# Token-mixing layer on 8 cores: all key, value and receptance tiles in pair stages 0 to 4, a weight ring of 5, 25, 30 and 38 slots, gate sigmoids put off

## The chip, the cores and the metric

The kernel runs on 8 cores of one Trainium2 chip. Each core computes 64 of the 512 tokens by itself; all eight read the same weights, and nothing is exchanged. The metric is device time in microseconds of the slowest core. The chip's engines are named as in the profile: PE (TensorE), DVE (VectorE), ACT (ScalarE), POOL (GpSimd), SP (SyncE, which here only issues DMAs).

## The reference

One layer of a hybrid decoder, all in float32, with D = 2048 and 512 tokens:

```
h = rms_norm(x);  p = h @ w_in        # q, k_att, v_att, rw, gate_a, gate_b
r, k, v, dw, da, dg = token_shift_mix(rw)
y_attn = sliding_window_attention(q, k_att, v_att, sinks)
y_rwkv = rwkv7_time_mix(r, k, v, dw, da, dg, ...)      # 16 heads of 64
merged = sigmoid(gate_a) * (y_attn @ w_branch_attn) + sigmoid(gate_b) * (y_rwkv @ w_branch_rwkv)
x = x + merged @ w_out;  h = rms_norm(x)
x = x + (silu(h @ ffn_gate) * (h @ ffn_up)) @ ffn_down;  out = rms_norm(x)
```

The time mixing keeps a 64 x 64 state for each head. The kernel computes it in blocks of 128 tokens, for two heads (a pair) at a time, so there are 8 pairs of heads.

## The kernel before

**Weights.** Every weight matrix is cut into slots of 512 KB (128 partitions x 1024 floats), 470 in all, which SP loads in one fixed order into a ring of SBUF buffers called `raw`. A *tile* is a strip of output columns with its slots. Narrow tiles have 2 slots: `k`, `v` (and `low`) are multiplied with all 512 tokens, in 16 steps of three float32r matmuls each (lines 1272 to 1274), and need the token matrix `H` and the split buffers `whi` and `wlo`; `r` is multiplied with 66 tokens (line 1267). Wide tiles (512 output columns for the core's 64 tokens, line 1257) need none of these: `gate` 0 to 7 with 8 slots each, `ba` 0 to 3 (attention branch) with 4, `bp` 0 to 3 (time mixing branch, pairs 0 to 5) with 3, `bb` (pairs 6 and 7) with 1, then `out` with 8, and the feed-forward tiles `fg`, `fu`, `fd`.

**Stages.** After a start (norm, attention) come pair stages 0 to 7 and a stage "end". In pair stage p each engine runs the blocks of pair p: token-major copies ("tok"), products of keys ("gram"), an 8 x 8 base inverse ("spread", "base": DVE works through 7 small steps and writes `Y` at line 1172), and four levels of block inversion (PE product at line 1566, ACT copy to `W1`, PE product at line 1592, DVE copy to `Y`). Between them stand the four steps of the recurrence of pair p - 1 (`chain_step`, `chain_end`), and the preparation of pair p + 1 (`prep_...`: decay, key norm, exponentials). The stage "end" holds the recurrence of pair 7, and its last write of `y_rwkv` releases `bb`. Lines of this kind are short and wait for each other from engine to engine.

**Fill.** Into these gaps PE gets the products of the weight tiles. `PHASES` says which tiles belong to which stage, `WOVEN` in which order their slots come, and `Fill` deals a stage's steps out by fixed shares (the place "base" gets 3.0, a chain place 0.7 or 0.9). The fill is part of the program order of every engine; nothing is decided at run time. Before, pair stage p holds v of pair p + 1, one gate tile, k and r of pair p + 2, 14 slots in all; stage 6 holds v7, gate 6 and gate 7; stage 7 holds ba 0 to 3 and bp 0; the end holds bp 1 to 3.

**Ring.** Up to slot `LATE_SLOT` (the first of gate 6, slot 126 of the order) the ring has 6 buffers. Behind the last narrow slot, which PE has done inside stage 6, `whi`, `wlo` and `H` are free, and the ring grows to 31 buffers over them; the last of these lie over preparation buffers, so SP waits there for the end of stage 6 (lines 589 to 592). SP takes its loads and waits strictly in order:

```
if RAW_AT[n] == RAW_RING and RAW_USE[n] == 0:
    sp.wait_ge(slot_done, LATE_SLOT)
```

**Gates.** The sum of a gate tile is turned to channel-major by PE, and ACT writes its sigmoid at once (line 650). ACT holds one table of functions at a time, and the change from one to another is an instruction of its own in the trace (ACT_TABLE_LOAD).

## Time and profile before

| | |
|---|---|
| median of 3 runs | 1099.39 us (1098.46 to 1100.16) |
| the profiled execution's own time | 1107.71 us |
| its span, slowest core | 1105.0 us (the others 1097.4 to 1103.1) |
| PE busy | 906.4 us, 82% of the span |
| DVE, ACT, POOL busy | 38%, 22%, 9% |
| DMA | 255.31 MB, mean 231 GB/s |
| chain that ended last | PE 48%, DMA 40%, DVE 6% |

The profiled execution carries the cost of profiling, so only differences of its numbers are set against the median. The mean shares hide that the program has two halves of different kind; the rows by stretch further down show them apart. Times are those of core 0, the slowest; a pair stage is told from the next by the matmuls of line 1497, which come once in each.

### The profile page before, as it was taken

The numbers are of one execution on the slowest core, as the hardware profiler recorded it, in microseconds if no ns is written. First come the engines' busy times: TensorE is split into PE (matmuls) and PEld (weight loads), VectorE is DVE, ScalarE is ACT, GpSimd is POOL, SyncE is SP. The second block draws the span as 40 slices with busy tenths as digits, with TensorE's granted clock in tenths as the row PEclk, the third lists the DMA queues.
The fourth block names the chain that finished last, engine by engine and source line by source line (L and its number), as shares of the span: only waits on it lengthen the run. The fifth ranks groups of instructions, "written<-read, shape, count | busy, mean of one in ns | idle before, by whom it ended". The sixth has DMA issues, their size and how long they took to land.

```text
span 1105.0 us, 17792 instructions; the slowest of 8 cores (1097.4 to 1105.0 us)
## 1 busy us (share of the span) xinstructions
PE 906.4 (82%) x7566; PEld 459.0 (42%) x7566; DVE 419.8 (38%) x772; ACT 239.3 (22%) x462; POOL 100.2 (9%) x50
## 2 busy tenths in 40 slices
PE   2698799999999999999989897666766667667675
PEld 1383576757576666657544431111111111111112
DVE  6930377667675867667656321000000000000002
ACT  6311323243343424243322301000000000000010
POOL 5400320111110211111000000000000000000000
PEclk9899899999999999999999999999999999999998
DMA  8358534434243434244499999999999999999993
GB/s 260 98 180 247 179 133 141 135 113 147 88 147 115 160 115 149 90 141 135 130 332 324 325 320 333 328 328 322 333 329 317 333 328 328 330 327 332 314 340 114
DMA packets 72382, 255.31 MB, mean 231 GB/s; under 512 B 8304, under 2 KB 9584, under 8 KB 72304
## 3 DMA queue, kind: packets, MB, share of 16 engines
q1 hardware_dynamic: 72304, 254.19, 71.2%
q8 instruction: 59, 0.97, 0.4%
q14 instruction: 19, 0.16, 0.1%
HBM read 253.63 MB, written 0.52 MB: 230 GB/s over the span
## 4 chain that ended last, share of the span: by engine, by line
PE 48%; DMA 40%; DVE 6%; ACT 2%; DVEq 1%; issue 1%; POOL 0%; SPq 0%; ACTq 0%
DMA raw<-w_slots 40%; PE bank L1257 10%; PE bank L1272 7%; PE bank L1274 5%; PE bank L1273 5%; PE bank L1267 3%; PE bank L1566 2%; PE bank L1592 2%; DVE H L1015 1%; DVEq L846 1%; PE bank L1292 1%; PE bank L1452 1%; PE bank L1441 1%; PE bank L1556 1%; PE bank L1342 1%
## 5 line engine op out<-in xcount | busy, mean ns | idle before, releaser
L1257 PE MATMUL bank<-raw,H 128*64 128x512 f32 x704 | 189.8, 616 | 85.5 <-DMA raw<-w_slots 82.5
L1272 PE MATMUL bank<-H,whi 128*128 128x512 f32 x272 | 127.2, 468 | 30.4 <-DVE wlo L851 13.6
L1257 PEld LDWEIGHTS bank<-raw,H 128*64 128x64 f32 x704 | 35.5, 134 | 229.6 <-DMA raw<-w_slots 192.4
L1250 PE MATMUL bank<-raw,G 128*64 128x512 f32 x352 | 94.9, 616 | 42.1 <-DMA raw<-w_slots 41.4
L615 POOL TENSOR_TENSOR wlo<-raw,whi 128x1024 fp32r<-128x1024 f32 x32 | 79.0, 2473 | 396.7 <-ACT whi L622 396.7
L1273 PE MATMUL bank<-H,whi 128*128 128x512 f32 x272 | 109.3, 402 | 0.0
L1274 PE MATMUL bank<-H,wlo 128*128 128x512 f32 x272 | 109.2, 402 | 0.0
L622 ACT ACTIVATE token_major<-bank 128x512 f32<-128x512 f32 x38 | 22.7, 597 | 386.6 <-PE bank L1257 386.6
L927 DVE TENSOR_TENSOR gate_n<-bank,rstd 128x256 f32<-128x256 f32 x11 | 4.7, 425 | 234.5 <-PE bank L1292 234.4
L1257 PE MATMUL bank<-raw,H_own 128*64 128x512 f32 x320 | 80.8, 617 | 6.0 <-DMA raw<-w_slots 6.0
L1272 PEld LDWEIGHTS bank<-H,whi 128*128 128x128 f32 x272 | 52.4, 193 | 56.7 <-issue 20.7
L1250 PEld LDWEIGHTS bank<-raw,G 128*64 128x64 f32 x352 | 17.7, 134 | 111.6 <-DMA raw<-w_slots 95.0
L1274 PEld LDWEIGHTS bank<-H,wlo 128*128 128x128 f32 x272 | 52.5, 193 | 12.4
L931 DVE TENSOR_TENSOR hid<-bank,rstd 128x256 f32<-128x256 f32 x11 | 4.7, 425 | 136.3 <-PE bank L1292 136.3
L1273 PEld LDWEIGHTS bank<-H,whi 128*128 128x128 f32 x272 | 53.1, 195 | 6.9 <-issue 1.4
L1292 PEld LDWEIGHTS bank<-cst,token_major 128*64 128x64 f32 x768 | 29.3, 139 | 30.3 <-issue 17.6
L622 ACT ACTIVATE whi<-raw 128x1024 fp32r<-128x1024 f32 x34 | 35.6, 1051 | 17.9 <-DMA raw<-w_slots 10.0
L1257 PEld LDWEIGHTS bank<-raw,H_own 128*64 128x64 f32 x320 | 19.0, 138 | 44.4 <-issue 29.0
L1292 PE MATMUL bank<-cst,token_major 128*64 128x64 f32 x768 | 31.7, 226 | 6.8 <-ACT token_major L622 6.8
L622 ACT ACTIVATE W<-bank 64x256 f32<-64x256 f32 (+2 forms) x56 | 22.8, 408 | 56.1 <-PE bank L1566 42.1
L1085 DVE STREAM_TRANSPOSE Yt<-Y 128x1024 f32<-128x1024 f32 x24 | 29.9, 1245 | 2.9
L1257 PE MATMUL bank<-raw,M 128*64 128x512 f32 x128 | 28.8, 595 | 2.0 <-DMA raw<-w_slots 1.9
(243 smaller groups left out, 1131.2 us busy)
## 6 DMA issues: line engine op xcount, KB each, us to landing
raw<-w_slots SPq DMA_DIRECT2D x470, 512.0 KB, 18.9
X<-xT SPq DMA_DIRECT2D x8, 512.0 KB, 13.0
ups<-w_ups SPq DMA_DIRECT2D x8, 192.0 KB, 7.5
cst<-consts SPq DMA_DIRECT2D x1, 512.0 KB, 13.8
resid<-x_own SPq DMA_DIRECT2D x1, 512.0 KB, 19.7
out<-final SPq DMA_DIRECT2D x2, 256.0 KB, 2.2
mask_stage<-mask_f SPq DMA_DIRECT2D x1, 224.0 KB, 2.7
att_const<-att_cst SPq DMA_DIRECT2D x1, 104.0 KB, 3.5
```

The source lines that it names most:

```text
L615: G.tensor_tensor(wlo[part][:], raw[RAW_AT[SPLIT_SLOTS[i]]][:], whi[part][:].bitcast(f32), SUB).then_inc(lo_pool, 1)
L622: return A.activation(dst, src, ACT.Copy, scale=scale)
L1085: V.transpose(Yt[:].rearrange("p u n -> p (u n)"), Y[:].rearrange("p u n -> p (u n)")).then_inc(yt_turned, 1)
L1250: return PE.matmul(down_acc[c][heads[e], :], G2[t.index % 2][:, k, :], columns, start=t.index == 0 and k < 2, stop=t.index == NF - 1 and k ...
L1257: return PE.matmul(dense[BANK[s.tile]][heads[k_at % 2], :], tokens, columns, start=k_at < 2, stop=k_at >= t.slots * WM_K - 2)
L1267: done = PE.matmul(bank[half, 0:t.width], raw[RAW_AT[s.slot]][:, at:at + P][:, half], tokens[:, s.k, :], start=s.tile_start, stop=s.tile_end)
L1272: PE.matmul(bank[:], hi, H[:, s.k, 0, :], start=s.tile_start, stop=False)
L1273: PE.matmul(bank[:], hi, H[:, s.k, 1, :], start=False, stop=False)
L1274: return PE.matmul(bank[:], lo, H[:, s.k, 0, :], start=False, stop=s.tile_end)
L1292: done = PE.matmul(sum_out(s)[half, i * OWN:(i + 1) * OWN], token_major[s % 2][:, i * P:(i + 1) * P][:, half], stacked, start=True, stop=True)
L1566: done = PE.matmul(bank[diag, u * QUARTER:(u + 1) * QUARTER] .rearrange("p (g n) -> p g n", n=1 << level), Ln[diag, u, diag], second_halve ...
L1592: done = PE.matmul(bank[diag, u * QUARTER:(u + 1) * QUARTER], Yt[diag, u, diag], W1[diag, u, 0:QUARTER], start=True, stop=True)
```

## The change

**Tiles.** A table now says what stands in each pair stage and in which order. The three tiles v6, v7 and k7 and the small r7 move out of stages 5 and 6 and one of their like is added to each of stages 1, 3 and 4 (stage 4 takes r7 as well). Stage 5 holds gates 5 and 6, stage 6 gate 7, ba 0 and ba 1, stage 7 ba 2, ba 3 and bp 0; the end is as before. More buffers of `v` (3) and `r` (4) hold what is now made ahead.

**Steps.** From stage 5 to the end a wide step is half as long: 256 columns instead of 512, so that the fill can be dealt out more finely.

**Ring.** It has 5 buffers at first, 25 from the first slot of stage 5 (slot 118) on, 30 from 25 slots behind the first slot of stage 7, 38 from 30 slots behind the first slot of the end. SP waits at each growth for what lies in the memory: all narrow slots done; the end of stage 6 (`prep_ready` and `gateup_read` of pair 7); the last level of stage 7 (`level_ready`). The decay and gate weights of pair 7 get a buffer of their own (`last_ups`).

**ACT.** Gate sums are copied as they are, and their sigmoids follow in the next pair stage behind the sigmoids of `prep_decay` and `prep_iclr`. The root of the key norm moves from behind the first level to right behind `chain_end`, which ends with a root too; on PE the product that it needs (`prep_norm`) moves ahead of the first level.

```diff
+RINGS = (5, 25, 30, 38)
+PAIR_TILES = ["v1 g0 k2 r2", "v2 g1 k3 v3 r3", "v4 g2 k4 r4", "v5 g3 k5 k6 r5", "v6 g4 v7 k7 r6 r7",
+              "g5 g6", "g7 a0 a1", "a2 a3 b0", "b1 b2 b3"]
+PAIR_WEAVE = ["01101112111233", "0110111211123344", "01101112111233", "0110111211123344", "011011121112334455",
+              "", "", ""]
+OPEN_PAIR = 5
-LATE_SLOT = FIRST_SLOT[TILE_AT["gate", 6]]
+LATE_SLOT = SLOT_AT[STREAM[OPEN_PAIR][0]]
+GROWTH = [LATE_SLOT + RINGS[0], SLOT_AT[STREAM[PAIRS - 1][0]] + RINGS[1], SLOT_AT[STREAM["end"][0]] + RINGS[2]]
+        parts = 2 if t.wide and phase in HALF_STEPS else 1
+        cost = 950.0 / parts if t.wide else {T_SEQ: 700.0, KEYS: 330.0, SHIFTED: 125.0}[t.width]
...
+    waiting = collections.deque(range(RINGS[0]))
     for n in range(N_SLOTS):
-        b = n % short if n < start else (n - start + start % short) % long
+        if n in GROWTH:
+            stage = GROWTH.index(n)
+            waiting.extendleft(reversed(range(RINGS[stage], RINGS[stage + 1])))
+        b = waiting.popleft()
+        waiting.append(b)
...
-                if RAW_AT[n] == raw_over_prep and RAW_USE[n] == 0:
+                    sp.dma_start(last_ups[:], w_ups[PAIRS - 1]).then_inc(last_ups_loaded, 16)
+                if RAW_AT[n] == over_shape and RAW_USE[n] == 0:
 
                     sp.wait_ge(shaped, len(SHAPED))
-                    sp.wait_ge(bonus_read, PAIRS)
+                if RAW_AT[n] == RINGS[1] and RAW_USE[n] == 0:
+
                     sp.wait_ge(prep_ready, PAIRS)
                     sp.wait_ge(gateup_read, PAIRS)
-                if n - RAW_RING_LATE == BB_SLOT:
+                if RAW_AT[n] == RINGS[2] and RAW_USE[n] == 0:
+
+                    sp.wait_ge(bonus_read, PAIRS)
+                    sp.wait_ge(level_ready, PAIRS * (LEVELS - BASE_LEVELS))
+                    sp.wait_ge(y_fin, PAIRS - 1)
+                if RAW_BEFORE[n] == BB_SLOT:
...
+            def open_gates():
+
+                for j in unopened:
+                    A.activation(gate_at(j), gate_at(j), ACT.Sigmoid).then_inc(gate_ready, 1)
+                unopened.clear()
...
                     prep_iclr(p + 1)
+                open_gates()
...
                 fill("base")
+                if more:
+                    prep_root(p + 1)
...
                     if level == BASE_LEVELS and more:
-                        prep_root(p + 1)
                         prep_exps(p + 1)
```

On PE, the end of pair stage 4 before: the last steps of k6, the last level product (`W`, `Yt`), the two slots of r6, the bonus product, and the first products of stage 5.

```order
L1274 MATMUL bank<-H,wlo_73 128x512
L1582 MATMUL bank<-W_113,Yt 64x64 x8
L1267 MATMUL bank<-H_own,raw_62 64x66 x16
L1267 MATMUL bank<-H_own,raw_63 64x66 x16
L1365 MATMUL bank<-bonus_in,cst 64x64 x2
L1494 MATMUL bank<-cst,bvec 128x128 x3
```

The same place now, where k7 ends and r6 and r7 follow:

```order
L1322 MATMUL bank<-H,wlo_72 128x512
L1315 MATMUL bank<-H_own,raw_62 64x66 x14
L1636 MATMUL bank<-W_100,Yt 64x64 x8
L1315 MATMUL bank<-H_own,raw_62 64x66 x2
L1315 MATMUL bank<-H_own,raw_58 64x66 x16
L1315 MATMUL bank<-H_own,raw_59 64x66 x16
L1315 MATMUL bank<-H_own,raw_60 64x66 x16
L1419 MATMUL bank<-bonus_in,cst 64x64 x2
L1548 MATMUL bank<-cst,bvec 128x128 x3
```

The last narrow slot, to which the growth of the ring is tied, now stands at the end of stage 4, right ahead of the bonus product.

On PE in stage 5, before: from the product of `chain_end` (`ysq`) over the fill to the first level product (`Y`, `Ln`) and the product for the key norm (`kap`).

```order
L1482 MATMUL bank<-ysq,cst 64x64 x2
L1272 MATMUL bank<-H,whi_71 128x512
L1273 MATMUL bank<-H,whi_71 128x512
L1274 MATMUL bank<-H,wlo_73 128x512
L1257 MATMUL bank<-raw_62,H_own 64x512 x2
L1257 MATMUL bank<-raw_63,H_own 64x512 x2
L1257 MATMUL bank<-raw_58,H_own 64x512 x2
L1566 MATMUL bank<-Y_109,Ln 64x32 x16
L1351 MATMUL bank<-kap,cst 128x512
```

The same place now:

```order
L1536 MATMUL bank<-ysq,cst 64x64 x2
L1304 MATMUL bank<-raw_159,H_own 64x256 x2
L1304 MATMUL bank<-raw_160,H_own 64x256 x4
L1405 MATMUL bank<-kap,cst 128x512
L1622 MATMUL bank<-Y_109,Ln 64x32 x16
L1304 MATMUL bank<-raw_161,H_own 64x256 x4
```

One narrow step and three wide slots have become one half and one whole wide slot, and the product for the key norm (`kap`) stands ahead of the level product.

On SP, the place where the ring grows, before:

```order
L546 DMA raw4_62<-w_slots 128x1024
L546 DMA raw5_63<-w_slots 128x1024
L546 DMA raw6_156<-w_slots 128x1024
L546 DMA raw7_157<-w_slots 128x1024
L546 DMA raw8_158<-w_slots 128x1024
```

and now:

```order
L571 DMA raw0_58<-w_slots 128x1024
L571 DMA raw1_59<-w_slots 128x1024
L571 DMA raw2_60<-w_slots 128x1024
L611 DMA last_ups_157<-w_ups 128x384
L571 DMA raw5_158<-w_slots 128x1024
L571 DMA raw6_159<-w_slots 128x1024
```

The first load into new memory is the 7th of the wide slots before and the 6th now, and the load of `last_ups` stands ahead of it.

## Rows read from the trace of the kernel before

**Rows 1.** Page, part 2: the span in 40 slices.
```profile
GB/s 260 98 180 247 179 133 141 135 113 147 88 147 115 160 115 149 90 141 135 130 332 324 325 320 333 328 328 322 333 329 317 333 328 328 330 327 332 314 340 114
```

**Rows 2.** By stretch: length, busy of PE, PEld, DVE, ACT, POOL; clock, DMA.
```profile
451.30:511.00 59.70, 58.87 (x628) 39.09 (x627) 40.66 (x75) 22.32 (x44) 12.18 (x5) 1.00 0.38 128
...
538.80:570.90 32.10, 29.14 (x348) 15.00 (x347) 21.09 (x37) 10.37 (x21) 0.00 (x0) 0.95 0.97 305
570.90:612.00 41.10, 38.04 (x534) 22.32 (x534) 22.28 (x53) 12.04 (x29) 0.00 (x0) 1.00 1.00 324
...
541.00:1085.00 544.00, 405.72 (x2742) 124.91 (x2739) 73.36 (x162) 53.95 (x111) 0.00 (x0) 1.00 0.99 326
...
1080.00:1105.00 25.00, 13.10 (x68) 5.76 (x66) 8.08 (x13) 2.48 (x5) 0.00 (x0) 0.85 0.25 88
```

**Rows 3.** Timeline of SP from 536 us: start, length, engine, line, count.
```profile
538.75 19.23 SPq L546 DMA_DIRECT2D raw<-w_slots  x20
```

**Rows 4.** Page, part 6: the weight loads, KB each, us to landing.
```profile
raw<-w_slots SPq DMA_DIRECT2D x470, 512.0 KB, 18.9
```

**Rows 5.** Timeline of PE: line 1497 opens stages 5, 6 and 7.
```profile
451.31 0.83 PE L1497 MATMUL bank<-cst,vbuf 128*128 128x128 f32 x6
...
511.04 0.72 PE L1497 MATMUL bank<-cst,vbuf 128*128 128x128 f32 x5
...
570.91 0.72 PE L1497 MATMUL bank<-cst,vbuf 128*128 128x128 f32 x5
```

**Rows 6.** Timeline of PE: inside a narrow step; the two slots of an r tile; two wide slots.
```profile
400.93 0.39 PE L1272 MATMUL bank<-H,whi 128*128 128x512 f32 x1
401.16 0.40 PE L1273 MATMUL bank<-H,whi 128*128 128x512 f32 x1
...
508.19 2.09 PE L1267 MATMUL bank<-H_own,raw 128*64 128x66 f32 x64
...
542.63 1.94 PE L1257 MATMUL bank<-raw,H_own 128*64 128x512 f32 x8
```

**Rows 7.** PE waits from 0 to 160 us: engine, line, releaser, total, times, longest.
```profile
PE bank L1257 <- DMA raw<-w_slots: 6.0, 9, 1.3
```

**Rows 8.** SP waits from 511 to 640 us, same columns.
```profile
SPq L591 <- DVE bonus L1002: 7.9, 1, 7.9
```

**Rows 9.** Timeline of DVE in stages 6 and 7.
```profile
532.19 1.23 DVE L1172 TENSOR_TENSOR Y<-inverse,cst 128x1024 f32<-128x1024 f32 x1
...
546.66 1.25 DVE L1085 STREAM_TRANSPOSE Yt<-Y 128x1024 f32<-128x1024 f32 x1
...
552.51 1.25 DVE L1085 STREAM_TRANSPOSE Yt<-Y 128x1024 f32<-128x1024 f32 x1
...
559.38 0.69 DVE L986 SCALAR_TENSOR_TENSOR zn_qown<-zn_qown,bvec 128x512 f32<-128x512 f32 x1
...
566.80 0.68 DVE L1202 COPY Y<-bank 64x512 f32<-64x512 f32 x1 [4.23 <-PE bank L1582]
...
589.01 1.23 DVE L1172 TENSOR_TENSOR Y<-inverse,cst 128x1024 f32<-128x1024 f32 x1
```

**Rows 10.** Timeline of PE: first level product of stage 6, first and second of stage 7.
```profile
540.52 1.12 PE L1566 MATMUL bank<-Y,Ln 64*64 64x32 f32 x32
...
593.46 1.12 PE L1566 MATMUL bank<-Y,Ln 64*64 64x32 f32 x32
...
598.11 1.01 PEld L1566 LDWEIGHTS bank<-Y,Ln 64*64 64x64 f32 x32 [0.88 <-DVEq L1203]
```

**Rows 11.** Timeline of ACT in stage 7.
```profile
585.02 0.28 ACT L622 ACTIVATE utok<-bank 128x128 f32<-128x128 f32 x1 [0.55 <-PE bank L1452]
...
587.70 0.28 ACT L622 ACTIVATE rhs<-bank 128x128 f32<-128x128 f32 x1 [2.40 <-PE bank L1445]
...
591.44 1.28 ACT L779 ACT_TABLE_LOAD   x1
592.73 0.31 ACT L779 ACTIVATE ynorm<-bank,eps 128x64 f32<-128x64 f32 x1
```

207 lines of the change are left out of this document (112 added, 95 removed).

## The prediction

> **What bounds the kernel now.** I read the page's slices first [rows 1]. Up to slice 19 the DMA engines move 80 to 260 GB/s, from slice 20 (552 us) to slice 38 they move 314 to 344 without a gap. So there are two programs one behind the other: a first one in which something else is the limit, and a second one that is a plain stream of weights. The busy times by stretch tell what limits the first: in stage 5 PE is busy for 58.87 of 59.70 us, at clock 1.00 and with DMA at 0.38; from 541 to 1085 us DMA is at 0.99 and 326 GB/s while PE is busy for 406 of 544 [rows 2]. The stream begins at 538.75 us, when SP issues 20 loads at once [rows 3]: that is the moment at which the last narrow slot of v7 is done and the ring grows. A slot of 512 KB [rows 4] takes 524288 B / 326 GB/s = 1.608 us. The stream ends at about 1085.1: from 1080 on 25 us x 88 GB/s = 2.2 MB are moved, 0.5 of them the output, and 1.7 MB are 5.1 us of stream [rows 2]. Behind it lie 19.9 us of last products and norm, which the change leaves alone.
>
> So the time is: the moment from which the stream runs unbroken, plus its slots, plus 19.9. A faster or slower engine before that counts only by that moment, and later PE, DVE and ACT count for nothing as long as the ring keeps SP free to load.
>
> **How far ahead the stream can begin.** Stage 5 begins at 451.3 us [rows 5]. The stages before it get three narrow tiles and r7 more. The matmuls of a narrow step start 0.23 us apart [rows 6], so a step is 0.70 and a tile of 16 steps 11.2: three are 33.6. Two r slots take 1.9 (508.19 to the next product at 510.1) [rows 6]. PE stands still for 0.8 us in a stage [rows 2], and more fill covers some of it: -1.0 over four stages, between 0 and -3. Every added step needs its split weights; POOL is busy for 12 of 60 us and will be for about 17 of 71, ACT for 22: they hide beside PE. The ring of 5 instead of 6 can only hurt where PE waits for a load now, in the start, 6.0 us in 9 waits [rows 7]; one buffer less is at most one slot, 1.6 us, for a burst of loads. I take +1.0, between 0 and 6. Stage 5 then begins, and the last narrow slot is done, at 451.3 + 33.6 + 1.9 - 1.0 + 1.0 = 486.8 us, 52 us ahead of 538.75. The stream has 8 slots more to carry (gate 5), 352 instead of 344, and finds about one of them loaded instead of six: 13 x 1.608 = 21 us given back. With no other limit that is 31 us.
>
> **What limits it then.** PE's work ahead of the end of stage 7 is the same, only in another order, and the stream cannot be further ahead of PE than the ring is long. Counting slots from the first of gate 5 as 0: stage 7 begins with slot 32, the end with slot 43. The second growth is at slot 32 + 25 = 57 and waits for the end of stage 6; the third is at slot 43 + 30 = 73 and waits for the last level of stage 7; slot 90 waits for the end of the recurrence. The stream would like slot 73 at 486.8 + 73 x 1.608 = 604. So I need the length of stages 5, 6 and 7.
>
> *Stage 6*, 59.9 us now (511.04 to 570.91 [rows 5]). (a) From its start to the write of `Y`: 21.2 us in stage 6 (532.19), 18.1 in stage 7 (589.01 - 570.91), where the fill is as thin (19 slots, against 16 in future stage 6) [rows 5, 9]. I take 18.1. (b) From there to the first level product: 8.3 us in stage 6, 4.5 in stage 7 [rows 9, 10]. The fill is as thin as in stage 7, but ACT has decay, iclr, the square and now the sigmoids of the gates ahead of the chain's last copy, and PE the key norm product: 5.4, between 4.0 and 6.2. (c) The levels. The first as in stage 7, 4.65 us (593.46 to 598.11) [rows 10]. The second and third are set by DVE with its preparation in between: 5.3 (546.66 to 552.51 less half a microsecond of idling) and 6.9 (552.51 to 559.38). The fourth is 8.1 us (559.38 to 567.48), 4.23 of them waiting for PE and its fill [rows 9]; with that thinned it is 4.6. Then 3.4 us to the next stage, of which one half slot goes: 2.9. Together 24.4. Sum (a) to (c): 47.9 us. *Stage 5* is the same with one sum less to turn: 47.4. *Stage 7*, 41.7 us now up to its last level write, has no preparation and is a chain of short waits already: 8 slots less give 0.4 in (b) and 1.5 over four levels: 39.8. That makes 135.1 us for the three, where they take 59.7 + 59.9 + 41.7 = 161.3 now, and where 35.5 us of PE work has gone. Bounds: below, PE's own work, 59.7 - 24.3 + 8.1 = 43.5 for stage 5, 45 for stage 6 and 38 for stage 7 (four levels of 4.4 behind 18.1 and 4.0): 126.5. Above, what they take now: 161.3.
>
> A half step costs half of a wide slot's 0.93 us (1.86 for two to the next product [rows 6]) or up to 0.93; the trace has none. I take the half, because behind it PE waits for DVE anyway.
>
> The sigmoids of ACT stand ahead of the recurrence's last `rhs` now. In stage 7 they need a table load of their own. Between `utok` and `rhs` ACT has 587.70 - 585.30 = 2.4 us; the load takes 1.28 and the next instruction begins 0.01 behind it [rows 11], so that 1.28 + 0.38 for a sigmoid fit in. In the other stages the number of loads stays at three. The Trainium skill, page "ScalarE: Activation LUTs", section "What ACT_TABLE_LOAD costs", counts a drain to every change of table and some 2.66 us in all. By that page the load would not fit and stage 7 would end about 0.7 us later. The row speaks for the smaller figure.
>
> **The sum.** The last level of stage 7 ends at 486.8 + 135.1 = 621.9. From there slots 73 to 351 and the residual's 512 KB, 280 x 1.608 = 450.2 us, with 1.6 for one slot still held back by the last fill and 2.0 until the first has landed: the stream ends at 1075.7, the span at 1095.6, where it is 1105.0. The end of the recurrence follows about 19 us later, at 641, slot 90 is wanted at 649: no gap. The profiled execution took 1107.71 and the median is 1099.39, so I set the difference, -9.4 us, against the median: **1090 us**. By the same formula the change breaks even when the last level ends at 631.3, that is when the three stages take 144.5 us.
>
> **Rivals.**
>
> *1. The stages don't shrink (slower).* Stages 5 to 7 are ping-pong between PE, ACT and DVE, and what is taken out of the fill comes back as waiting. For it: in stage 6 PE idles for 5.5 us although it holds 26 us of fill, and in stage 7 DVE is busy for 22.3 of 41.1 us and PE waits as well [rows 2]. Against it: in stage 5 PE does not idle, so its fill was on the path. If they keep their 161.3 us, the last level ends at 648.1 and the time is 1116; from 144.5 us on it is slower than now. The clock can add to it: from 538.8 to 570.9 us it is 0.95, which is 3.2 us at 1.2 GHz, while PE stood still for 3 of 32 us; in stage 7, with 3 of 41 us idle, it is 1.00 [rows 2]. One such fall in each of the three stages would be 1.6 us each, 1095 us together with my forecast. The Trainium skill, page "TensorE: Matmul & The Clock Gate", section "HAM oscillation — how this bites in real kernels", says that waits between bursts of matmuls bring the array back to half rate, again and again; by it thinner fill is dangerous, and the fall in stage 6 agrees.
>
> *2. The ring is long enough.* Then 1099.4 - 31 = 1068. It needs the last level of stage 7 at 604, so 117 us for three stages, under the bound of 126.5. Against it speaks also that SP waited 7.9 us for the end of stage 6 at its growth before [rows 8], without a gap only because 20 loads were queued.
>
> *3. The first part gets longer than its work.* With 5 buffers a burst of gate slots beside two narrow tiles starves PE. Each microsecond goes through whole; at 6 us for the start and 1 for each of five stages the time is 1090 + 10 = 1100, no change. For it: only the waits of the start [rows 7]; against it DMA at 0.38 to 0.40 in these stages [rows 2].
>
> **Chances.** Forecast, three stages in 126 to 142 us, 1081 to 1097: 0.74. Rival 1: 0.16. Rival 2: 0.04. Rival 3: 0.06. No change means within 0.2%, about 2.2 us, which is what a measurement of this kernel can tell. Faster 0.76, the same 0.09, slower 0.15. For the time, 1077 to 1103: the lower end takes some of the way to rival 2, the upper end three stages in 148 us.
>
> **What would show it.** Right: stage 5 begins at 485 to 489 us; 20 loads are issued at once there; SP waits for stage 7's last level and DMA falls below 0.9 in the 15 us ahead of it, and nowhere later; stages 5, 6 and 7 take about 47, 48 and 40 us; the last part, from that level to the end, is 474 us. Wrong: a start of stage 5 behind 495, a stage over 52 us, a clock under 0.95 in stages 5 to 7, or a gap in the stream behind 650 us.

## The result: 18 us slower, and the profile after

The changed kernel takes 1117.91 us (median; 1113.14 to 1117.91 in the runs compared), the kernel before 1099.39. The ratio is 1.0154, 95% interval 1.0123 to 1.0185. I forecast 1090 and gave slower a chance of 0.15: the forecast was wrong, and the time lies outside its range.

In the profiled execution cores 4 to 7 were disturbed (1100.7 to 1131.3 us), so I read core 0, whose span is 1112.3 us where it was 1105.0. The stages by stretch (length, busy of PE, PEld, DVE, ACT, POOL; granted clock, DMA share, GB/s), in the form of [rows 2]:

```profile
215.60:290.20 74.60, 70.20 (x676) 49.22 (x675) 42.88 (x81) 23.34 (x46) 15.16 (x6) 0.98 0.35 118
290.20:350.50 60.30, 59.17 (x628) 39.03 (x627) 40.53 (x79) 21.59 (x44) 9.62 (x4) 1.00 0.38 127
350.50:426.70 76.20, 71.80 (x676) 50.34 (x675) 42.87 (x80) 23.34 (x46) 15.13 (x6) 0.96 0.34 114
426.70:501.30 74.60, 71.07 (x740) 50.16 (x739) 43.88 (x86) 22.53 (x45) 12.11 (x5) 1.00 0.37 120
501.30:555.60 54.30, 48.05 (x580) 31.67 (x579) 33.45 (x71) 18.92 (x42) 0.00 (x0) 0.83 0.99 321
555.60:609.10 53.50, 45.71 (x596) 30.77 (x595) 33.68 (x71) 19.20 (x43) 0.00 (x0) 0.88 0.71 219
609.10:650.20 41.10, 36.40 (x516) 25.16 (x514) 22.11 (x51) 12.39 (x29) 0.00 (x0) 0.87 0.59 198
650.20:1090.00 439.80, 336.54 (x1908) 96.18 (x1906) 31.66 (x75) 31.54 (x62) 0.00 (x0) 0.98 0.99 330
```

These are stages 1 to 7 and the part behind them. The stream runs again from two microseconds behind 650.2 us on and is then unbroken, as forecast. What is late is that moment: 650.2 where I had 621.9. Ahead of it DMA stands at 0.71 and 0.59 in stages 6 and 7, as SP waits for PE to give ring buffers back (from 501 to 662 us; total, times, longest):

```profile
SPq L571 <- PE bank L1304: 101.0, 38, 9.5
```

So the loss lies wholly ahead of the last level of stage 7, in two parts:

| | forecast | core 0 | difference |
|---|---|---|---|
| stage 5 begins | 486.8 | 501.3 | +14.5 |
| stages 5, 6, 7 | 47.4 + 47.9 + 39.8 = 135.1 | 54.3 + 53.5 + 41.1 = 148.9 | +13.8 |
| last level of stage 7 ends | 621.9 | 650.2 | +28.3 |
| from there to the end | 473.7 | 462.1 | -11.6 |
| span | 1095.6 | 1112.3 | +16.7 |

Core 0 is among the late ones. On cores 1 and 3 the last level ends at 640.8 and 644.8 us, and stages 5, 6 and 7 take 143.3 and 144.1 us. The difference is in stage 6 (53.5 us on cores 0 and 2, 50.5 to 50.6 on the other six) and in stage 7 (41.1 against 39.2 to 39.3).

Three of the four signs that I had named for "wrong" came: a start of stage 5 behind 495, stages over 52 us, and a clock under 0.95 in all of stages 5 to 7. There is no gap in the stream behind its restart.

What PE waits for in stage 1, core 0 (engine, line, releaser; total, times, longest); stage 3 has the same three:

```profile
PE bank L1320 <- POOL wlo L647: 1.7, 1, 1.7
PE bank L1608 <- DVEq L1249: 1.5, 1, 1.5
PE bank L1506 <- ACT rhs L654: 1.0, 1, 1.0
```

In stage 5 (the first three) and in stage 6 (the others):

```profile
PE bank L1646 <- ACT W L654: 1.9, 1, 1.9
PE bank L1506 <- ACT rhs L654: 1.8, 2, 1.4
PE bank L1340 <- ACT token_major L654: 0.8, 1, 0.8
...
PE bank L1608 <- DVEq L1249: 2.7, 1, 2.7
PE bank L1506 <- ACT rhs L654: 2.4, 3, 1.7
PE bank L1646 <- ACT W L654: 1.4, 1, 1.4
```

Two of these can be followed to their cause. ACT in stage 5 (start, length, engine, line, what; idle before and its releaser):

```profile
529.11 0.39 ACT L654 ACTIVATE gate_b<-bank 128x256 f32<-128x256 f32 x1 [2.79 <-PE bank L1340]
529.51 1.28 ACT L729 ACT_TABLE_LOAD   x1
530.80 0.63 ACT L729 ACTIVATE grow<-csum 128x512 f32<-128x512 f32 x1
...
532.10 0.75 ACT L654 ACTIVATE W<-bank 64x256 f32<-64x256 f32 x2
```

The copy of a gate sum, which belongs to the fill, waits 2.79 us for PE. The exponentials of the next pair with their table load stand behind it, and `W`, for which PE's level product waits, behind both. `W` comes at 532.1, and PE goes on after 1.87 us:

```profile
532.99 1.76 PE L1646 MATMUL bank<-W,Yt 64*64 64x32 f32 x32 [1.87 <-ACT W L654]
```

DVE in stage 1:

```profile
268.78 0.69 DVE L917 TENSOR_TENSOR proj<-bank,rstd 128x512 f32<-128x512 f32 x1
269.57 1.96 DVE L926 TENSOR_TENSOR kbuf<-proj 128x512 f32<-128x512 f32 x1
...
272.97 3.35 DVE L1024 RECIPROCAL bvec<-bvec 128x512 f32<-128x512 f32 x1
276.39 0.75 DVE L1026 SCALAR_TENSOR_TENSOR bvec<-kbuf,cp,bvec 128x512 f32<-128x512 f32 x1
277.22 0.85 DVE L1246 COPY Y<-bank 32x256 f32<-32x256 f32 x2
```

DVE shapes the key tile, then does the key norm of the next pair with its reciprocal, and only then copies the third level to `Y`. PE's last level waits for that copy.

### The profile page after: what moved, and what is told of

Read it like the earlier page. It is cut to its first block, busy times and chain, and to the rows that moved or that the text cites. A ratio compares the mean times of both kernels' runs of the same rounds, so it can differ in the third digit from the quotient of the medians.

```text
span 1131.3 us, 18228 instructions; the slowest of 8 cores (1100.7 to 1131.3 us)
## 1 busy us (share of the span) xinstructions
PE 946.4 (84%) x7774; PEld 512.3 (45%) x7774; DVE 417.1 (37%) x772; ACT 241.3 (21%) x470; POOL 100.7 (9%) x50
## 4 chain that ended last, share of the span: by engine, by line
PE 51%; DMA 33%; DVE 8%; ACT 3%; DVEq 2%; issue 1%; POOL 1%; SPq 0%; ACTq 0%
DMA raw<-w_slots 33%; PE bank L1304 12%; PE bank L1320 7%; PE bank L1321 5%; PE bank L1322 5%; PE bank L1315 4%; PE bank L1646 1%; PE bank L1340 1%; PE bank L1622 1%; DVEq L890 1%; DVE H L1061 1%; PE bank L1612 1%; POOL wlo L647 1%; PE bank L1636 1%; DVE bvec L1024 1%
## 5 line engine op out<-in xcount | busy, mean ns | idle before, releaser
L1304 PE MATMUL bank<-raw,H 128*64 128x512 f32 x704 | 183.3, 612 | 67.5 <-DMA raw<-w_slots 65.3
L1320 PE MATMUL bank<-H,whi 128*128 128x512 f32 x272 | 130.7, 481 | 32.2 <-DVE wlo L895 12.6
L1304 PEld LDWEIGHTS bank<-raw,H 128*64 128x64 f32 x704 | 38.1, 135 | 202.5 <-DMA raw<-w_slots 162.7
L1321 PE MATMUL bank<-H,whi 128*128 128x512 f32 x272 | 117.4, 431 | 0.0
L1322 PE MATMUL bank<-H,wlo 128*128 128x512 f32 x272 | 116.3, 428 | 0.0
L1304 PE MATMUL bank<-raw,H_own 128*64 128x512 f32 (+1 forms) x416 | 93.7, 559 | 2.6 <-DMA raw<-w_slots 2.6
L1320 PEld LDWEIGHTS bank<-H,whi 128*128 128x128 f32 x272 | 57.5, 211 | 62.4 <-issue 23.6
L1297 PEld LDWEIGHTS bank<-raw,G 128*64 128x64 f32 x352 | 18.5, 137 | 106.2 <-DMA raw<-w_slots 88.8
L1322 PEld LDWEIGHTS bank<-H,wlo 128*128 128x128 f32 x272 | 58.1, 214 | 13.4
L1321 PEld LDWEIGHTS bank<-H,whi 128*128 128x128 f32 x272 | 58.4, 215 | 8.7 <-issue 0.8
L1340 PEld LDWEIGHTS bank<-cst,token_major 128*64 128x64 f32 x768 | 30.8, 145 | 31.3 <-issue 17.2
L1304 PEld LDWEIGHTS bank<-raw,H_own 128*64 128x64 f32 x416 | 26.7, 151 | 32.4 <-issue 18.0
L1239 DVE COPY_PREDICATED Y<-masks,bank 64x256 f32<-64x256 uint8 x32 | 13.9, 433 | 53.9 <-PE bank L1646 53.4
L654 ACT ACTIVATE W<-bank 64x256 f32<-64x256 f32 (+2 forms) x56 | 22.8, 407 | 40.8 <-PE bank L1617 18.7
## 6 DMA issues: line engine op xcount, KB each, us to landing
resid<-x_own SPq DMA_DIRECT2D x1, 512.0 KB, 18.1
```

The source lines that it names most:

```text
L654: return A.activation(dst, src, ACT.Copy, scale=scale)
L1239: V.copy_predicated(second_halves(Y[heads[h], :, heads[h]], level), level_mask(level, h).unsqueeze(1).to_broadcast([HALF, UNITS, QUARTER]) ...
L1297: return PE.matmul(down_acc[c][heads[e], :], G2[t.index % 2][:, k, :], columns, start=t.index == 0 and k < 2, stop=t.index == NF - 1 and k ...
L1304: return PE.matmul(dense[BANK[s.tile]][heads[k_at % 2], part], tokens, columns, start=k_at < 2 and s.columns[0] == 0, stop=k_at >= t.slots ...
L1320: PE.matmul(bank[:], hi, H[:, s.k, 0, :], start=s.tile_start, stop=False)
L1321: PE.matmul(bank[:], hi, H[:, s.k, 1, :], start=False, stop=False)
```

## The experiments

Each row of this table is core 0 of the profiled execution of one kernel: the lengths of the eight stages, from one stage's first product to the next one's, and the end of the last level of stage 7. As the time is that of the slowest core, the next column gives this end over cores 0 to 3. The ratio is to the kernel before, timed on the same chip.

| kernel | stages 0 to 4 | 5 | 6 | 7 | last level | cores 0 to 3 | ratio (95%) |
|---|---|---|---|---|---|---|---|
| before | 53.4 59.7 59.7 59.7 59.7 | 59.7 | 59.9 | 41.7 | 612.6 | 609.9-612.7 | 1 |
| changed | 56.4 74.6 60.3 76.2 74.6 | 54.3 | 53.5 | 41.1 | 650.2 | 640.8-650.2 | 1.0154 (1.0123-1.0185) |
| e1 whole steps | 56.6 74.7 60.2 76.3 74.6 | 54.3 | 52.8 | 41.7 | 651.0 | 648.6-658.3 | 1.0169 (1.0135-1.0204) |
| e2 ACT as before | 53.8 74.8 59.7 74.0 73.0 | 55.4 | 52.5 | 38.7 | 637.9 | 637.9-653.1 | 1.0157 (1.0127-1.0186) |
| e3 ACT's part alone | 53.4 60.2 60.3 60.2 60.2 | 60.3 | 60.1 | 41.8 | 615.5 | 615.5-622.8 | 1.0042 (1.0027-1.0057) |
| e4 exponentials first | 53.7 78.3 60.3 79.8 80.1 | 51.4 | 50.1 | 38.7 | 650.1 | 650.1-655.7 | 1.0200 (1.0177-1.0222) |
| e5 ring opens at stage 6 | 57.3 59.7 59.7 59.7 59.7 | 65.7 | 50.9 | 40.8 | 615.2 | 606.9-615.2 | 0.9981 (0.9970-0.9993) |
| e6 waits filled | 57.6 76.1 60.4 76.1 74.7 | 57.6 | 50.7 | 45.0 | 659.1 | 646.2-659.1 | 1.0223 (1.0205-1.0241) |
| e7 exponentials first, late | 56.2 73.1 60.2 73.0 76.1 | 51.4 | 49.8 | 39.0 | 635.3 | 635.3-644.5 | 1.0164 (1.0108-1.0219) |
| e8 key norm behind | 56.7 74.6 62.3 75.2 76.7 | 55.2 | 48.0 | 39.9 | 649.9 | 644.0-651.2 | 1.0171 (1.0147-1.0195) |
| e9 thinner fill | 57.2 76.1 60.3 76.2 74.6 | 53.6 | 52.5 | 41.7 | 654.2 | 645.4-654.2 | 1.0354 (1.0335-1.0374) |
| e10 two gates forward | 69.2 71.8 59.8 59.7 59.7 | 65.7 | 55.9 | 40.8 | 639.7 | 639.7-646.1 | 1.0085 (1.0053-1.0118) |
| e11 one gate forward | 67.3 59.7 59.7 59.7 59.8 | 65.7 | 50.8 | 38.3 | 618.2 | 618.2-628.6 | 1.0014 (0.9998-1.0030) |
| e12 both orders | 56.3 76.1 60.3 76.3 74.6 | 46.2 | 48.3 | 40.6 | 634.8 | 629.5-638.7 | 1.0045 (1.0028-1.0062) |
| e13 and ACT old, early | 53.8 76.6 59.7 76.6 73.0 | 45.3 | 52.6 | 40.9 | 638.4 | 629.7-638.4 | 1.0022 (1.0010-1.0034) |
| e14 and gate 4 later | 57.2 76.6 59.7 76.6 69.9 | 49.3 | 47.6 | 41.4 | 636.9 | 629.6-636.9 | 1.0025 (1.0015-1.0036) |

**e1: the half steps.**

```diff
-HALF_STEPS = [*range(OPEN_PAIR, PAIRS), "end"]
+HALF_STEPS = []
```

> The changed kernel with whole wide steps of 512 columns again in stages 5 to 7 and the end (HALF_STEPS empty), nothing else. Theory A (the loss is PE standing still for ACT in stages 5 to 7 and the clock falling behind it, whatever the grain of the fill): stages 5, 6, 7 stay at 53, 51, 39 us within 2 and the time within 4 us of the changed kernel's 1117. Theory B (the half steps cost PE time of their own: twice the weight loads and 0.13 us of start each): stage 5 and 6 shrink by 4 us each, less clock at half rate, time 1108 or under.

On core 0 nothing moved: 54.3, 52.8 and 41.7 us, and the intervals of the ratios overlap. The half steps neither cost nor give anything that these runs tell.

**e2 and e3: ACT's part.** e2 undoes it in the changed kernel, e3 adds it alone to the kernel before. The main lines of e2 (the places of the root, of `prep_norm` and of the sigmoids go back as well):

```diff
-                    copy(gate_at(j), sum_tiles(s)).then_inc(sum_read[s % 2], 1)
-                    unopened.append(j)
+                    A.activation(gate_at(j), sum_tiles(s), ACT.Sigmoid).then_inc(sum_read[s % 2], 1)
```

> The changed kernel with ACT's part undone: sigmoid of a gate at once, the root behind the first level and PE's key norm product behind the first level product, as in the kernel before; tiles, ring and half steps stay. Theory A (the gate sum's copy, put ahead of the exponentials and the second level's W, and the sigmoids ahead of rhs, are what PE waits for): the waits for rhs fall by 0.4 us a stage, but the gate sum still stands ahead of the exponentials, so stage 5 stays over 51 and the time falls by 0 to 4 us. Rival (the new ACT order is the main loss): stages 5 and 6 at 47 to 49 us, time 1105 or under.

> The kernel before with ACT's part alone: gate sums copied and their sigmoids put off to the next stage's sigmoids, root and key norm product ahead of the first level. Theory A: PE is full in stages 0 to 5, the put-off sigmoids delay one rhs a stage by 0.4 us: 0 to +3 us against before. Rival (ACT's order alone loses what the change loses): +8 us or more. A gain would be 1 to 3 us, from one wait less at the last level.

e3 is the clear one: stages 1 to 5 of the kernel before grow by 0.5 to 0.6 us each, and the ratio is 1.0042, or 4.6 us, a little more than theory A's 3. Undone in the changed kernel it takes 0.6 us out of stage 2 and 1.6 out of stage 4, and stage 5 gets 1.1 longer. The 2.2 us less in stage 3 are not to be trusted: over the cores this stage is 73.9 to 76.7 us in e2 and 73.1 to 76.3 in the changed kernel. The time stays the same, so ACT's part is not the main cause.

**e4 and e7: the exponentials ahead of the first level's fill on ACT**, in all stages and in stages 5 and 6 alone.

```diff
+                    if level == BASE_LEVELS and more and p >= OPEN_PAIR:    # e4: every p
+                        prep_exps(p + 1)
                     fill("level_a", level - BASE_LEVELS)
                     fill("level_b", level - BASE_LEVELS)
-                    if level == BASE_LEVELS and more:
+                    if level == BASE_LEVELS and more and p < OPEN_PAIR:    # e4: no p
                         prep_exps(p + 1)
```

> The changed kernel with one move on ACT: the exponentials of the next pair stand ahead of the fill of the first level, so that the gate sum's copy no longer stands ahead of them. Theory A: the wait of 1.9 us for W at the second level of stage 5 goes, and with it the fall of the clock from 529 to 546 us; stage 5 at 47 to 49 us, last level 5 us earlier, time 5 to 9 us less than the changed kernel (1108 to 1113). Rival (the clock falls because PE's work is thin, not by that one wait): the fall comes at another place, stage 5 stays over 51 us and the time within 3 us of 1117.

> The changed kernel, with the exponentials of the next pair ahead of the first level's fill on ACT in stages 5 and 6 alone (an earlier run had them there in every stage). In the changed kernel the copy of a gate sum stands ahead of them in stage 5, waits 2.8 us for PE, and the first level's W waits behind both; PE stands still for 1.9 us and the clock is at half for 17 us from there. Theory A (this order on ACT makes the overrun of stage 5): stage 5 takes 50.5 to 52.5 us where it took 53.6, stages 0 to 4 are those of the changed kernel, the last level of stage 7 ends 3 to 4 us earlier, ratio 1.011 to 1.013. Theory B (another wait of the same kind takes its place): stage 5 stays at 53 to 55, ratio 1.015.

In both, stage 5 falls from 54.3 to 51.4 us on core 0 (50.1 to 50.4 on cores 1 to 5 of e7, where the changed kernel has 53.4 to 54.3). That is between what the two theories of e4 wanted, and what theory A of e7 did. In e4 it was lost again in the stages with narrow tiles, where the splits of the weights (`whi`, and `wlo` after it) come behind the exponentials on ACT. PE's wait for `wlo` in stage 1 of e4, where it was 1.7:

```profile
PE bank L1320 <- POOL wlo L647: 3.9, 2, 2.2
```

e7 does not have that, its last level ends at 635.3 to 645.1 on cores 0 to 5, and yet its ratio is no better, with a wide interval. In the profiled execution cores 6 and 7 were late, at a lower clock, and the time is that of the slowest core. Core 6, stages 5 to 7 by stretch:

```profile
498.10:553.00 54.90, 49.43 (x580) 32.52 (x579) 33.43 (x71) 19.02 (x42) 0.00 (x0) 0.74 1.00 339
553.00:606.00 53.00, 47.82 (x596) 31.71 (x595) 33.65 (x71) 19.06 (x43) 0.00 (x0) 0.79 0.62 193
606.00:648.60 42.60, 39.52 (x516) 27.13 (x514) 22.09 (x51) 12.50 (x29) 0.00 (x0) 0.75 0.61 192
```

and core 0 of the same execution:

```profile
495.10:546.50 51.40, 43.85 (x580) 28.94 (x579) 33.40 (x71) 18.99 (x42) 0.00 (x0) 0.91 0.99 346
546.50:596.30 49.80, 42.63 (x597) 28.21 (x595) 33.66 (x71) 19.08 (x43) 0.00 (x0) 0.95 0.74 219
596.30:635.30 39.00, 34.30 (x516) 23.46 (x514) 22.14 (x51) 12.54 (x29) 0.00 (x0) 0.93 0.66 212
```

With the same instructions, a mean clock of 0.74 to 0.79 instead of 0.91 to 0.95 costs 3.5, 3.2 and 3.6 us a stage. That is a price for the clock in thin stages: a rate lower by a fifth costs 6 to 9%.

**e6: PE kept busy at its longest waits**, by products that compute nothing of use.

```diff
+            def warm(bank, n):
+                for _ in range(n):
+                    PE.matmul(bank[:, 0:P], ident, ones, start=True, stop=True, skip_group_check=True)
...
                 fill("chain_a", t)
+                if OPEN_PAIR <= q + 1 < PAIRS and t == NB - 1:
+                    pe.wait_ge(gram_read, (q + 2) * GRAMS)
+                    warm(R[1], 8)
...
+                    if p >= OPEN_PAIR and level == LEVELS - 1:
+                        warm(R[2], 12)
...
+                    if p >= OPEN_PAIR and level == BASE_LEVELS:
+                        warm(R[3], 9)
                     pe.wait_ge(w1_read, at + 1)
```

> The changed kernel with products that compute nothing of use (128x128, about 0.14 us each) on PE at the three places of stages 5, 6 and 7 where it waits longest: 8 ahead of the last rhs of stages 5 and 6, 9 ahead of the first level's W, 12 ahead of the last level's transpose. No wait is taken away. Theory A1 (the clock falls because PE stands still there, and the fall is what makes stages 5 to 7 longer than forecast): the clock stays whole or falls for 3.4 us at most a stage, where it was at half for 17, 7 to 14 and 10 to 14 us, the three stages take 136 to 140 us together in place of 143 to 149, and the ratio to the kernel before falls from 1.015 to 1.005 to 1.010. Theory A2 (the waits themselves are the length; what PE does in half clock is hidden beside them): the clock recovers but the stages stay at 143 to 149, or grow by the products' own time, ratio 1.014 to 1.022.

Stage 6, where it worked best:

```profile
563.40:614.10 50.70, 47.28 (x655) 33.49 (x654) 33.67 (x71) 19.11 (x43) 0.00 (x0) 1.00 0.62 198
```

The clock is whole for the stage, PE busy for 47.28 of 50.70 us, and it still takes 50.7 on all eight cores, where the changed kernel takes 53.5 at clock 0.88 and 50.6 at 0.93 (core 1). So the fall of the clock costs core 0 at most 2.8 us of this stage and core 1 nothing, and something else keeps the stage at 50. The products took 0.25 us each, 2.05 for the first 8, in place of the 0.14 expected. Stages 5 and 7 got longer by them, and in stage 5 the clock did not recover (0.88), so that e6 speaks for stage 6 alone. There theory A1 fails: the fall is at most half of the 5.6 us over the forecast on core 0, and none of the 2.7 on core 1.

**e8: the key norm behind the third level's copy on DVE**, in all stages.

```diff
-                        (prep_sums, prep_key, prep_norm, prep_decayed)[level - BASE_LEVELS](p + 1)
+                        (prep_sums, prep_key, lambda p: None, prep_decayed)[level - BASE_LEVELS](p + 1)
...
                     V.drain().then_inc(level_ready, 1)
+                    if more and level == BASE_LEVELS + 2:
+                        prep_norm(p + 1)
```

> The changed kernel, with DVE's key norm (three instructions with the reciprocal, 4.5 us) behind the copy of the third level to Y in place of ahead of it, in all stages. In the changed kernel PE's last level waits for this copy: 1.5 us in stage 1, 1.8 in stage 3, 2.7 in stage 6. Theory A (DVE's order there sets the wait): these waits go, stages 1 and 3 get 1 to 1.8 us shorter each, stage 6 2 to 2.7, the clock falls in stages 1 and 3 go too, ratio 1.009 to 1.012. Theory B (DVE's work is merely moved to a place where the next stage waits for it, its prep_ready): a new wait of PE for DVE at the start of the next stage or at the last level of 2 to 5 us, ratio 1.015 to 1.03.

Theory A held in stage 6 alone. This stage falls from 53.5 to 48.0 us at clock 0.99, and set against e6 with its whole clock it is 50.7 to 48.0: 2.7 us, which is the wait that is gone. What came for it is this:

```profile
PE bank L1421 <- DVEq L1041: 1.2, 1, 1.2
...
PE bank L1550 <- DVEq L1043: 0.5, 1, 0.5
```

In the thick stages theory B held. In stage 1 the wait of 1.5 us for `Y` is gone and this one has come, further on, so that the stage keeps its 74.6 us:

```profile
PE bank L1564 <- DVE bonus L1048: 2.0, 1, 2.0
```

Stage 2, where PE had not waited for `Y`, grows from 60.3 to 62.3, and stage 4 by 2.1. An order that is right for a thin stage was wrong for a thick one here.

**e9: fill thinner still.** Stage 6 with gate 7 alone (8 slots for 16), stage 7 with ba 0 alone (4 for 11).

```diff
-              "g5 g6", "g7 a0 a1", "a2 a3 b0", "b1 b2 b3"]
+              "g5 g6", "g7", "a0", "a1 a2 a3 b0 b1 b2 b3"]
```

> The changed kernel with the fill of stages 6 and 7 thinned once more: stage 6 holds gate 7 alone (8 slots in place of 16), stage 7 ba 0 alone (4 in place of 11), the end the rest. Stage 5 is the control. Theory A (a floor: these stages are as long as the chain from engine to engine through pair p, and fill below it costs and gives nothing): stage 6 stays at 49 to 51 us and stage 7 at 38 to 40, however thin their fill. Theory B (fill is still on the path, and the forecast of 0.6 to 0.9 us for each slot taken out holds): stage 6 falls by 5 to 7 us to 44 to 46, stage 7 by 4 to 6 to 33 to 36. The time says little here, as 15 slots more stand behind the last level: by theory A the last part grows and the ratio is 1.01 to 1.03.

Stages 6 and 7 on core 4, by stretch:

```profile
552.00:601.40 49.40, 40.46 (x499) 27.95 (x499) 32.97 (x69) 17.74 (x41) 0.00 (x0) 0.78 0.44 130
601.40:640.70 39.30, 31.88 (x442) 23.70 (x442) 21.25 (x49) 12.08 (x28) 0.00 (x0) 0.76 0.36 122
```

Stage 6 is 48.9 to 52.5 us over the cores, stage 7 39.3 to 42.3. Eight and seven slots less take out 1.7 us at the best (50.6 to 48.9 on core 1) in stage 6, where theory B wanted 5 to 7, and nothing in stage 7. The lower clock, 0.71 to 0.83 in stage 6, may hide some of it. With 24 slots (e5), 20 (e11), 16 (e7) and 8 (e9) stage 6 is 50.9, 50.8, 49.8 and 48.9 to 52.5, though e5 and e11 have ACT's old order and e7 its own. So in all these orders a stage with preparation stands at about 50 us whatever its fill, which looks like a floor.

**e5, e10, e11: where the ring opens.** In e5 the tiles are those of the kernel before but for v7 in stage 5 and gate 5 in stage 6; ACT works as before, and the steps are half from stage 6 on.

```diff
+PAIR_TILES = ["v1 g0 k2 r2", "v2 g1 k3 r3", "v3 g2 k4 r4", "v4 g3 k5 r5", "v5 g4 k6 r6",
+              "v6 k7 v7 r7", "g5 g6 g7", "a0 a1 a2 a3 b0", "b1 b2 b3"]
+OPEN_PAIR = 6
```

> The tiles of the kernel before, but for one exchange: v7 stands in stage 5 and gate 5 in stage 6, and the ring of 5, 25, 30 and 38 buffers grows with the first slot of stage 6. ACT works as in the kernel before, steps are half from stage 6 on. Every stage keeps a thick fill: stage 5 has one narrow tile more and one gate less (59.7 + 11.2 - 7.4 = 63.5 us), stage 6 24 wide slots (22.3 us of fill where it had 26.1), stage 7 is as before. Theory A (the loss comes from stages whose fill is too thin, with waits and a halved clock in them): no stage loses, at most one fall of the clock of 3.4 us in stage 6, the last level of stage 7 ends within 3 us of where it ends in the kernel before (611 to 615), the stream begins 24 us earlier with 8 slots more (12.9 us), and the time is 8 to 12 us below the kernel before: ratio 0.989 to 0.993. Theory B (the new ring, its growth or the loads ahead of time cost by themselves, whatever the fill): the time is at or above the kernel before, ratio 1.00 to 1.01.

e5 beats both kernels, by little: 0.9981 (0.9970 to 0.9993), the medians being 2.7 us apart. Its stages 5 to 7:

```profile
457.80:523.50 65.70, 62.32 (x628) 45.64 (x627) 44.93 (x85) 18.92 (x40) 9.62 (x4) 1.00 0.20 65
523.50:574.40 50.90, 46.40 (x661) 31.66 (x660) 33.75 (x72) 23.30 (x46) 0.00 (x0) 1.00 0.99 320
574.40:615.20 40.80, 39.64 (x612) 27.06 (x610) 22.92 (x53) 12.00 (x29) 0.00 (x0) 1.00 1.00 333
```

The clock is whole, the last level ends at 615.2 (612.6 before) and the ring opens at 523.5 where it was 538.75: 15.2 us earlier, with 8 slots more at 524288 B / 332 GB/s = 1.58 us each: 15.2 - 12.6 = 2.6 us. So with whole stages the new ring does what it should, and theory B of e5 fails. I had expected 8 to 12, from a stage 5 of 63.5 us that begins at 451.3 as before; it took 65.7 and began at 457.8. DMA stands at 0.20 in it: its tiles have 8 slots only, and a ring of 5 lets nothing more be loaded ahead.

e10 and e11 carry 16 and 8 slots less behind the opening, by gates moved to stages 0 and 1 (e10), or to stage 0 (e11). Against e5, e10 has these tiles:

```diff
-PAIR_TILES = ["v1 g0 k2 r2", "v2 g1 k3 r3", "v3 g2 k4 r4", "v4 g3 k5 r5", "v5 g4 k6 r6",
-              "v6 k7 v7 r7", "g5 g6 g7", "a0 a1 a2 a3 b0", "b1 b2 b3"]
+PAIR_TILES = ["v1 g0 g1 k2 r2", "v2 g2 g3 k3 r3", "v3 g4 k4 r4", "v4 g5 k5 r5", "v5 g6 k6 r6",
+              "v6 k7 v7 r7", "g7 a0 a1", "a2 a3 b0", "b1 b2 b3"]
```

> The kernel that opened the ring at stage 6 (0.998 of the kernel before), with gates moved forward: two gate tiles in stages 0 and 1 and one each in stages 2 to 4, so that stage 5 has v6, k7, v7 and r7, stage 6 gate 7, ba 0 and ba 1, stage 7 ba 2, ba 3 and bp 0. ACT as in the kernel before. Theory A (stages 6 and 7 stand at a floor of about 50 and 40 us whatever their fill, and from stage 6 on the time is the stream's): the two gates cost 7.4 us each of PE time in stages 0 and 1, stage 6 begins at 535 to 540 us, the last level of stage 7 ends at 624 to 630, the stream carries 336 slots in place of 352 (16 x 1.59 = 25 us less for 15 later): 8 to 12 us below the kernel that opened at stage 6, ratio to the kernel before 0.987 to 0.992. Theory B (the fall of the clock or the ring of 5 starves the stages with 22 slots): stages 0 and 1 take over 70 us each, or stage 6 over 52, ratio 0.995 to 1.005.

> The same with one gate moved forward: two gate tiles in stage 0, one in stages 1 to 4, stage 6 with gates 6 and 7 and ba 0 (20 slots), stage 7 with ba 1 to 3 and bp 0 (15). Theory A: half of the step of the kernel with two gates, 4 to 6 us below the one that opened at stage 6, ratio 0.992 to 0.995. Theory B: no gain over it, ratio 0.997 or more.

Both gained nothing, and e10, at 1.0085, came out even above its theory B: against the kernel before, stages 0 and 1 of e10 grew by 15.8 and 12.1 us, not by 7.4 each, and stage 0 of e11 by 13.9. PE's longest waits in these two stages of e10:

```profile
PE bank L1309 <- ACT gate_a L691: 3.5, 2, 1.7
PE bank L1575 <- DVE Ln L1168: 2.9, 2, 2.7
PE bank L1314 <- POOL wlo L646: 2.9, 3, 1.7
```

The largest is new: a tile's first product waits for ACT to read the sum of an earlier gate, as the tiles take two banks in turn. The ring of 5, of which my theory B spoke, is the smaller part (1.7 us of waiting for loads). Stage 6 was over 52 us in e10 as well, at 16 slots and clock 0.80 (core 0), where it was 50.8 in e11 at 20 slots and 0.97.

**e12: both orders, in stages 5 and 6 alone** (e7 and e8 together, stages 0 to 4 as changed): `prep_exps` ahead of the fill on ACT, and on DVE

```diff
-                        (prep_sums, prep_key, prep_norm, prep_decayed)[level - BASE_LEVELS](p + 1)
+                        (prep_sums, prep_key, prep_norm if p < OPEN_PAIR else lambda p: None,
+                         prep_decayed)[level - BASE_LEVELS](p + 1)
...
+                    if more and level == BASE_LEVELS + 2 and p >= OPEN_PAIR:
+                        prep_norm(p + 1)
```

> The changed kernel with two orders changed in stages 5 and 6 alone, stages 0 to 4 as they are: on ACT the exponentials ahead of the first level's fill, on DVE the key norm (with the reciprocal) behind the copy of the third level to Y. Each alone took 2 to 4 us out of one of these stages. Theory A (the floor of about 50 us is the chain from engine to engine in its written order, on ACT behind a gate sum and on DVE behind the key norm; both waits count): stages 5 and 6 take 47 to 48.5 us each, close to the 47.4 and 47.9 that were forecast, stage 7 39 to 40, the three 134 to 137, the last level of stage 7 ends 5 to 8 us earlier than in the changed kernel, ratio 1.006 to 1.011. Theory B (the floor is something else, what one order gives another wait takes): stages 5 and 6 stay at 49.5 to 52, the three at 139 or more, ratio 1.012 to 1.016.

```profile
499.70:545.90 46.20, 40.86 (x580) 26.86 (x579) 33.54 (x71) 18.99 (x42) 0.00 (x0) 0.99 1.00 330
545.90:594.20 48.30, 42.09 (x597) 28.30 (x596) 33.66 (x71) 19.32 (x43) 0.00 (x0) 0.96 0.90 289
594.20:634.80 40.60, 36.27 (x515) 25.02 (x514) 22.21 (x52) 12.35 (x29) 0.00 (x0) 0.88 0.62 194
```

46.2, 48.3 and 40.6 us are 135.1 together, which is the sum that was forecast (133.3 to 135.6 over the cores, where the changed kernel has 143.3 to 148.9). The ratio falls from 1.0154 to 1.0045 (1.0028 to 1.0062), more than theory A asked. So the floor of 50 was the written order: ACT's copy of a gate sum ahead of `W`, and DVE's key norm ahead of `Y`. The clock recovered with it, from 0.83 to 0.99 in stage 5.

The 8.1 us less in stage 5 (core 0) can be followed from one copy to `Y` to the next. Second level 7.2 to 5.4 us: the wait for `W` is gone. Third 7.1 to 4.1: the key norm no longer stands ahead of the copy. From there to the end of the stage 12.8 to 9.5: here the clock of the changed kernel was 0.50 until 550.3 us, with PE busy throughout and DVE waiting for it:

```profile
551.17 0.68 DVE L1248 COPY Y<-bank 64x512 f32<-64x512 f32 x1 [5.09 <-PE bank L1636]
```

Read so, about 4.8 us of the 8.1 are the two orders and 3.3 the clock. This split is a reading of core 0's trace; no run shows the two apart in stage 5.

**e13 and e14: stages 0 to 4.** e13 is e12 with ACT's old order in stages 0 to 4; e14 has gate 4 in stage 5 besides (24 slots there).

```diff
+                    if j < OPEN_PAIR:
+                        A.activation(gate_at(j), sum_tiles(s), ACT.Sigmoid).then_inc(sum_read[s % 2], 1)
+                        return
...
-                if more:
+                if more and p >= OPEN_PAIR:
                     prep_root(p + 1)
...
-"v6 g4 v7 k7 r6 r7", "g5 g6",
+"v6 v7 k7 r6 r7", "g4 g5 g6",
```

> The kernel with both orders changed in stages 5 and 6 (1.0045), and ACT's part of the change undone in stages 0 to 4 alone: there gate sigmoids are written at once and the root stands behind the first level, as in the kernel before; in stages 5 and 6 all is as in that kernel. Theory A (part of the late start of stage 5 is ACT's new order in the stages that are full of narrow tiles; ACT's part alone cost 0.5 us in each stage of the kernel before): stage 2 59.7 in place of 60.3, stage 3 74 in place of 76, stage 4 73 in place of 74.6, stage 5 begins 3 to 5 us earlier, the last level of stage 7 too, ratio 0.999 to 1.002. Theory B (the overrun is the narrow tiles' own, whatever ACT does): stages 1, 3 and 4 stay within 1 us of 75, 76 and 74.6, ratio 1.003 to 1.006.

> The same, with gate 4 moved from stage 4 to stage 5: stage 4 holds v6, v7, k7, r6 and r7, stage 5 gates 4, 5 and 6 (24 wide slots in place of 16), stage 6 gate 7, ba 0 and ba 1 as before. Theory A (a stage at its floor takes 8 more slots for little: stage 6 was 50.8 us with 24 slots and 50.7 with 16): stage 4 gets 6 to 7 us shorter, stage 5 grows from 46 to 49 to 51, stage 5 begins 6 to 7 us earlier, the last level of stage 7 ends 2 to 4 us earlier, the last part keeps its length, ratio 0.003 below the run beside it, 0.995 to 0.999. Theory B (with both orders changed stage 5 is at PE's own work, and 8 slots cost their 7.4 us): stage 5 takes 53 to 54 us, the last level ends where it did, ratio equal to the run beside it.

Stages 1, 2 and 4 of e13:

```profile
213.70:290.30 76.60, 71.77 (x676) 50.16 (x675) 42.48 (x80) 24.33 (x46) 15.51 (x6) 0.96 0.35 114
290.30:350.00 59.70, 58.87 (x628) 39.10 (x627) 40.53 (x79) 22.53 (x44) 9.64 (x4) 1.00 0.38 127
426.60:499.60 73.00, 71.22 (x740) 50.09 (x739) 41.91 (x86) 24.76 (x46) 12.28 (x5) 1.00 0.41 127
```

Stages 2 and 4 come out at what was forecast for them (59.7 and 59.7 + 13.1 = 72.8). Stages 1 and 3 do not; there waits of 2.1 us for `wlo` and 1.8 for `W` stand in stage 1. Theory A held for stages 2 and 4, B for 1 and 3. e14 shifted time and gained none, as theory B said of the time: stage 4 is 3.1 us shorter (4.5 on core 1) and stage 5 4.0 longer, between the two theories. With both waits gone, fill counts again in stage 5: 8 slots are 4.0 us. Neither kernel gets below the kernel before. Why stages 1 and 3 of e13 stand at 76.6 us stays open.

## Why the prediction was wrong, point by point

Two steps failed. The waits in stages 0 to 4 were put at -1.0 us, and these stages came out 14.4 us over their sum. The levels of stages 5 and 6, term (c), were put at 24.4 us each and took 31.2 and 29.0.

- *The stream of weights sets the time, from the last level of stage 7 on, and only the moment before it counts.* Right. DMA is at 0.99 and 330 GB/s behind 650.2. The break-even of 631.3 us fits only roughly. With the latest of cores 0 to 3, last levels at 638.7 (e12) and 638.4 (e13) go with 4.0 and 2.5 us over the kernel before, where the formula gives 7, and 650.2 (changed) and 653.1 (e2) with 18.5 and 16.5.
- *"Stage 5 then begins ... = 486.8 us"* failed by 14.5 us, and the step that failed is "-1.0 over four stages", waits that more fill would cover. The work for the tiles (33.6 and 1.9 us) was not too low: at clock 1.00 (e6, core 2) stage 1 has PE busy for 68.70 us, 9.8 more than the 58.87 before, where I added 11.2. In the table: stage 0 +3.0, stage 1 74.6 - 70.9 = +3.7, stage 2 +0.6, stage 3 +5.3, stage 4 74.6 - 72.8 = +1.8, together 14.4. More fill did not cover waits, it made new ones, for `wlo`, `Y` and `rhs`: PE stands still for 4.4 us in stages 1 and 3 and 3.5 in stage 4, where it was 0.8. The clock, 0.98 in stage 1 and 0.96 in stage 3, takes another 1.5 and 3.1 us, for which the sum had no term. The sentence "they hide beside PE" looked at the busy shares of POOL and ACT (12 and 22 of 60 us), not at the order in which their instructions stand. Of the 14.4, e13 gives 0.6 and 1.6 (stages 2 and 4) to ACT's new order. I cannot give the 3.0 of stage 0 to the change: this stage is 53.9 to 57.3 us on cores 0 to 3 of the changed kernel, and 53.7 to 57.5 over the cores of e5.
- *Rival 3* (the first part gets longer than its work) is what happened there, but by other means than I gave it. It does not load late: in stages 1 to 4 neither PE nor ACT, POOL or DVE waits for a load, and in stage 0 only ACT does, once, for 1.3 us. I had priced it at 6 us and 1 a stage, and given it 0.06. *Rival 2* (the ring is long enough) was rightly set low: DMA waits for buffers at 0.71 and 0.59 ahead of the last level, for longer than the 15 us that I gave.
- *"Sum (a) to (c): 47.9 us"* and *47.4 for stage 5* failed by 5.6 and 6.9 us on core 0, though e12 reached 48.3 and 46.2. The step that failed is (c), the levels. From the stage's start to the write of `Y` stages 5 and 6 took 17.2 and 17.9 us (forecast 18.1), from there to the first level product 5.9 and 6.6 (forecast 5.4), and the levels with what follows 31.2 and 29.0, where I had 24.4. In stage 5 the second level took 7.2 us for 5.3, by the wait for `W`, and the fourth 9.1 for 4.6, at half clock. The third, with the key norm ahead of the copy to `Y`, took 7.1 for 6.9: I had read its length from [rows 9] and so had taken over, as a cost that stays, an order that e12 could change. (b) counted ACT's decay, square and sigmoids, but nothing in (b) or (c) counted the exponentials with their table load, nor that a copy of a gate sum may stand ahead of them and of `W`. In stage 6 the miss of 5.6 is 2.8 us of clock (53.5 to 50.7, e6) and 2.7 us of DVE's order (50.7 to 48.0, e8).
- That e12 comes out at 135.1 is partly luck. Its parts are not mine: in stage 5 the third level takes 4.1 us for 6.9, the fourth 8.9 for 4.6, and what follows 0.6 for 2.9. Thinning gave at most 1.7 us a stage in the order as changed (e9), where the forecast came to 0.6 to 0.9 us for each slot, as the expectation of e9 puts it. *39.8 for stage 7* was right in size: 41.1 on cores 0 and 2, 39.2 to 39.3 on the others.
- *Rival 1* (waits come back, the clock falls) named the mechanism and mis-sized it. "One such fall in each of the three stages would be 1.6 us each": in stages where PE sets the pace this is the price. Stage 1 is 73.1 us at clock 1.00 (e6, core 2), 74.6 at 0.98 (changed kernel) and 76.1 at 0.96 (e6, core 0), with PE standing still for 4.4 us in each. In stage 5 the fall was much longer, from 533.2 to 550.3 us, right behind the wait of 1.87, as the rows below show. It cost about 3.3 us: in the third level, where the chain goes through DVE's key norm, the copy to `Y` waited only 0.30 us for PE, in the fourth 5.09. The Trainium skill, page "TensorE: Matmul & The Clock Gate", section "HAM oscillation — how this bites in real kernels", warns of waits between bursts. The trace agrees that the clock falls behind them. But the same 4.4 us of standing still went with three different clocks above, so the trace does not show when a wait brings a fall. Keeping the clock whole (e6) took 2.8 us out of stage 6 on core 0; taking the waits away (e12) cured both.

```profile
524.00:533.20 9.20, 7.33 (x146) 5.38 (x145) 4.93 (x11) 5.18 (x12) 0.00 (x0) 1.00 1.00 342
533.20:550.30 17.10, 17.10 (x169) 11.69 (x166) 10.36 (x14) 1.93 (x4) 0.00 (x0) 0.50 1.01 334
```

- *"280 x 1.608 = 450.2 us"*, the last part, came out shorter, 462.1 instead of 473.7. The profiled execution of the kernel before had its stream at 326 GB/s; this one has 330, which is 280 x (1.608 - 1.589) = 5.3 us of it. The remaining 6 us I leave open.
- *"I set the difference, -9.4 us, against the median"* keeps the median 5.6 us below the span, as it was before (1099.4 and 1105.0). This failed too. In the changed kernel the median is 5.6 us above the span of core 0. The falls of the clock differ from core to core, and the time is that of the slowest: core 1 ends at 1101.3 and core 0 at 1112.3 in the profile, and in the run with the median time the cores end between 1100.2 and 1116.0. By luck this +11.2 and the -11.6 above nearly cancel, so that the miss of 28 us comes out as the 28.3 of the last level.
- *The sigmoids beside the recurrence in stage 7* were right: after the table load of 1.28 us the sigmoid starts 0.02 later, and the last `rhs` is not held up: ACT still waits 0.66 us for PE ahead of it. The smaller of the two figures in the prediction held.

## What to carry to other kernels

Before work is taken out of a stage that looks bound by one engine, look for what each engine's written order puts ahead of the copy that this engine waits for: busy shares say nothing of it, and where that chain sets the length, thinning gave at most 1.7 us for 8 slots here. Two such orders were worth 1.1% (1.0154 to 1.0045). Where work is moved to earlier stages, its helpers (splits, bank readers, shaping) must fit between the instructions that stand there, also by their place in the queue.

## What the runs showed of the hardware

The granted clock of PE fell from 2.4 to 1.2 GHz for 17.1 us behind one wait of 1.87 us, with PE busy all through it. In stage 1, which PE sets, each 0.02 of mean clock cost 1.5 us (73.1, 74.6 and 76.1 us at 1.00, 0.98 and 0.96), and PE had stood still for the same 4.4 us in all three. In one execution a core ran three stages at a mean clock of 0.74 to 0.79 with the same instructions as core 0 at 0.91 to 0.95, and lost only 3 to 4 us in each. The change of ACT's table took 1.28 us at every place read here, with the next instruction 0.01 to 0.02 us behind it.
